# The gate projection of the state-space branch moved into the first steps of the grid attention

### What does this kernel compute?

```python
p = h @ w_in                              # q, k, v, z and the inputs of the SSD branch
q = axial_rope(p[..., :NA_WIDTH]...)      # NA_WIDTH = 512; k likewise
attn = neighbourhood_attention(q, k, v, kc, vc, rpb, rows)     # window and context keys in one softmax
...
cum = jnp.cumsum(dtc * a.reshape(g, e), axis=2)
seg = cum[:, :, :, None] - cum[:, :, None, :]
decay = jnp.exp(jnp.where(lower, seg, -jnp.inf))
m = cb[..., None] * decay * dtc[:, :, None]                    # the mask matrix of a head
y_diag = jnp.einsum("bcijge,bcjgep->bcigep", m, xc)
...
y = y.reshape(bsz, l, SSD_WIDTH) * jax.nn.silu(z)              # z: the gate, 512 columns of p
return rms_norm_2(y, norm_w), h_f, h_b
...
x = x + g1 * (jnp.concatenate([attn, y_ssd], axis=-1) @ w_out)
```

### What does the change do?

- The chunks of z come behind those of k. Of z's 48 products 12 stand in each of steps 0 to 3 of the grid attention (kind Z). ScalarE copies z raw out of PSUM and applies Silu to all of it once, after the last step; VectorE multiplies by the gate after the last step, in one place.
- The two splits that follow the release of z's chunks, and one that follows k's, stand in steps 1, 5 and 7; before, one split stood in step 13 and the two of z ahead of the steps.
- The last part of the k projection (C) stands in the list of the grid attention, in the same place as before. The second transposition of keys (K) uses a bank of the rotating small ones, ahead of step 0, in place of the bank of G and F.
- The steps at which the decays, mask matrices, carried rows, Y and O are issued are other ones (`DECAY`, `CARRIED`, `MIXED`, `WEIGHTED`).
- The operands of the out projection lie in the other half of `acts`, since z still reads the first.

```diff
-DECAY = (1, 2, 4, 5, 7, 8, 10, 11)
-SEGMENTS = [("G", 0), ("G", 1), ("K", 1), ("F", 0), ("G", 2), ("G", 3), ("F", 1), ("G", 4), ("G", 5), ("F", 2), ("G", 6),
-            ("G", 7), ("F", 3)]
-SEGMENT_STEP = {("K", 1): 1, **{("G", h): DECAY[h] - 2 for h in range(1, H)}, **{("F", n): 3 * n + 1 for n in range(4)}}
+DECAY = (0, 1, 5, 6, 8, 9, 11, 12)
+CARRIED = (3, 4, 8, 11)
+SEGMENTS = [("G", 0), ("G", 1), ("F", 0), ("F", 1), ("G", 2), ("G", 3), ("F", 2), ("G", 4), ("G", 5), ("F", 3), ("G", 6), ("G", 7)]
+SEGMENT_STEP = {**{("G", h): DECAY[h] - 1 for h in range(1, H)}, **{("F", n): CARRIED[n] - 2 for n in range(4)}}
+MIXED = (4, 5, 8, 9, 11, 12, 14, 15)
+WEIGHTED = (3, 4, 6, 8, 10, 12, 14)
...
-    first = [("S", 0), ("S", 1), ("G", 0), ("S", 2)]
+    first = [("S", 0), ("S", 1), ("G", 0), ("S", 2), ("C", 1), ("K", 1)]
     steps = []
     for i in range(2 * H):
         steps.append(("P", i))
-        steps.extend(x for x in SEGMENTS if SEGMENT_STEP.get(x) == i)
         if i + 3 < 2 * H:
             steps.append(("S", i + 3))
-        if i - 1 in DECAY:
-            steps.append(("Y", DECAY.index(i - 1)))
-        if i % 2 == 0 and i:
-            steps.append(("O", i // 2 - 1))
+        if i < 4:
+            steps.append(("Z", i))
+        if i in MIXED:
+            steps.append(("Y", MIXED.index(i)))
+        if i in WEIGHTED:
+            steps.append(("O", WEIGHTED.index(i)))
+        steps.extend(x for x in SEGMENTS if SEGMENT_STEP.get(x) == i)
...
-            rows_units(GC["z"], GU["z"], 4, 512, 512, both[:2], 2)
             kc, ku = GC["k"], GU["k"]
...
+            def gate_products(t, part_):
...
+                for k in range(4):
+                    ins = product(gbank(u)[:, :], both[t](4 * part_ + k), tuple(p[:, k, :] for p in w),
+                                  part_ == 0 and k == 0, part_ == 1 and k == 3)
...
             for i in range(2 * H + 1):
+                if i == 5:
+                    gate_rows_out(1)
+                if i - 2 in DECAY:
+                    h = DECAY.index(i - 2)
+                    act.wait_ge(seg_free, SEGMENTS.index(("G", h)) + 1)
+                    act.activation(E[h % 2], E[h % 2], ACT.Exp).then_inc(seg_exp, 1)
...
-                if i == 12:
-                    used(GC["k"] + 1)
+                if i in (4, 6):
+                    used(GC["z"] + i // 2 - 2)
+            for t in range(2):
+                gemm_gone(act, GU["z"] + t)
+            act.activation(sz, sz, ACT.Silu).then_inc(z_act, 1)
             pair_out(3)
...
-                if i in DECAY:
-                    decay(DECAY.index(i))
                 if i - 1 in DECAY:
-                    matrix(DECAY.index(i - 1))
-                if i == 13:
+                    decay(DECAY.index(i - 1))
+                if i - 2 in DECAY:
+                    matrix(DECAY.index(i - 2))
+                if i == 1:
                     used(GC["k"] + 1)
-                if i == 14:
+                if i in (5, 7):
+                    used(GC["z"] + i // 2 - 2)
+                if i == 16:
                     gated_rows(0)
                 if i == 16:
                     gated_rows(1)
```

More of the change, by code:

```diff
@@ L69 @@
          ("qkv", 12, 12, 2), ("moba_o", 4, 4, 2), ("mlp1", 32, 16, 1),
-         ("v", 2, 4, 2), ("xs", 2, 4, 1), ("bc", 2, 4, 1), ("q", 2, 2, 2), ("z", 2, 2, 2), ("k", 2, 6, 1),
+         ("v", 2, 4, 2), ("xs", 2, 4, 1), ("bc", 2, 4, 1), ("q", 2, 2, 2), ("k", 2, 6, 1), ("z", 2, 2, 2),
          ("out", 4, 4, 2), ("glu", 22, 22, 1)]
@@ L86 @@
          ("cum", 1), ("cumcol", 1), ("later", 1), ("xsrow", 4), ("brow", 1),
-         ("state", 2), ("cb", 2), ("nq", 2), ("nk", 1), ("na", 34), ("d2", 4)]
+         ("state", 2), ("cb", 2), ("nq", 2), ("nk", 1), ("na", 35), ("d2", 4)]
 def plan():
@@ L204, in grid_order @@
     for kind, i in first + steps + [("T", 0), ("T", 1)]:
-        if kind in ("S", "P", "T"):
+        if kind in ("S", "P", "T", "K"):
             units[(kind, i)] = n
@@ L408, in program @@
         w_summed = sem("mask_diagonals_summed")
+        z_act = sem("gate_rows_activated")
         w_mat, y_used, nqk_ready = sem("mask_matrix_ready"), sem("mask_matrix_used"), sem("nqk_rotated")
@@ L459, in window_unit @@
             return SU["na"] + unit_w[(kind, i)]
-        seg_bank, y_banks, pair_bank = (gbank(GU["out"]), (gbank(GU["out"] + 1), gbank(GU["out"] + 2)),
-                                        gbank(GU["out"] + 3))
+        seg_bank, y_banks, pair_bank = (gbank(GU["out"]), (gbank(GU["out"] + 1), gbank(GU["out"] + 3)),
+                                        gbank(GU["out"] + 2))
         def segment_out(eng, kind, i):
@@ L570, in _ @@
             sp.dma_start(bias[:, 0:4096], rpb_in).then_inc(rpb_loaded, 16)
-            for name in ("v", "xs", "bc", "q", "z", "k"):
+            for name in ("v", "xs", "bc", "q", "k", "z"):
                 load_all(name)
@@ L1244, in segment_start @@
                 else:
-                    gemm_gone(pe, ku + 2)
+                    gemm_gone(pe, ku + 4)
+            def gate_products(t, part_):
+                u = GU["z"] + t
+                if t == 0:
+                    weights_in(GC["z"] + part_)
+                if part_ == 0:
+                    gemm_start(u)
+                w = slot(GC["z"] + part_, 4, 512)
+                for k in range(4):
+                    ins = product(gbank(u)[:, :], both[t](4 * part_ + k), tuple(p[:, k, :] for p in w),
+                                  part_ == 0 and k == 0, part_ == 1 and k == 3)
+                if part_:
+                    ins.then_inc(gemm_ready, 1)
+                elif t:
+                    ins.then_inc(down_used, 1)
             def grid_work(kind, i):
@@ L1252, in grid_work @@
                     if i == 8:
-                        pe.wait_ge(seg_free, SEGMENTS.index(("K", 1)) + 1)
+                        gemm_gone(pe, ku + 5)
+                        small_gone(pe, window_unit("K", 1))
                     small_start(u)
@@ L1265, in grid_work @@
                     if i == 0:
-                        gemm_gone(pe, ku + 5)
+                        gemm_gone(pe, GU["z"])
                     elif i % 2 == 0:
@@ L1281, in grid_work @@
                 elif kind == "K":
-                    segment_start(kind, i)
                     pe.wait_ge(nqk_ready, 3)
-                    for at, src_ in key_pieces(i):
-                        ins = pe.transpose(seg_bank[:, at:at + P], src_, ident)
-                    ins.then_inc(seg_ready, 1)
+                    flip(window_unit(kind, i), key_pieces(i))
+                elif kind == "C":
+                    cols_unit(kc + i, ku + 5, (0, 1), (1, 1), of=grid_pair)
+                elif kind == "Z":
+                    gate_products(i // 2, i % 2)
                 elif kind == "F":
@@ L1295, in grid_work @@
                     if i == 0:
-                        for u in (ku + 3, ku + 4):
+                        for u in (ku + 5, GU["z"] + 1):
                             gemm_gone(pe, u)
@@ L1320, in _ @@
                 grid_work(kind, i)
-            cols_unit(kc + 1, ku + 5, (0, 1), (1, 1), of=grid_pair)
             for kind, i in steps_w[:-1]:
@@ L1328, in out_chunk @@
                 w = slot(GC["out"] + 2 * g + half, 4, 512)
-                for t, lhs in enumerate(rows_of(1, 4 * g)):
+                for t, lhs in enumerate(rows_of(0, 4 * g)):
                     u = GU["out"] + 2 * half + t
@@ L1773, in _ @@
                 small_empty(SU["xsrow"] + n, dst)
[L1774 to L1779, removed]
             small_empty(SU["brow"], Bcr[:, :, :, :].rearrange("p a b c -> p (a b c)"))
@@ L1802, in pair_out, with gate_rows_out @@
                 act.wait_ge(pair_ready, p + 1)
-                copy(acts[:, 1, 0, p * T:(p + 1) * T], pair_bank[:, 0:T]).then_inc(out_hi, 1)
+                copy(acts[:, 0, 0, p * T:(p + 1) * T], pair_bank[:, 0:T]).then_inc(out_hi, 1)
+            def gate_rows_out(t):
+                empty(GU["z"] + t, sz[:, t, :])
             for i in range(2 * H + 1):
+                if i == 5:
[4 more added lines that the diff above has]
+                    act.activation(E[h % 2], E[h % 2], ACT.Exp).then_inc(seg_exp, 1)
                 if i < 2 * H:
@@ L1811, in _ @@
                         .then_inc(small_free[u % 4], 1)
[L1812 to L1815, removed]
                 if i == 1:
                     context_keys(1)
+                    pair_empty(window_unit("K", 1), pair(nkT, 1))
+                    used(GC["k"] + 1)
+                if i == 3:
+                    gate_rows_out(0)
                 if i == 14:
@@ L1825, in _ @@
                         .then_inc(small_free[u % 4], 1)
-                if i == 2:
-                    segment_out(act, "K", 1)
-                    copy(pair(nkT, 1), seg_bank[:, :].rearrange("p (a b) -> p a b", a=2)).then_inc(seg_free, 1)
                 if i in (6, 10):
                     pair_out(i // 4 - 1)
-                if i == 12:
```

(38 more changed lines are left out.)

### What does the profiler show before the change?

One profiled execution on the slowest core, in us unless ns is written; L12 is line 12 of the kernel. 1 busy time (PEld: TensorE's weight loads), 2 busy tenths in 40 slices (PEclk: granted clock), 3 DMA queues, 4 the chain that ended last, 5 costly groups with the idle time before them and its releaser, 6 DMA issues. The chain is left out here.

```text
span 1011.2 us, 14855 instructions
## 1 busy us (share of the span) xinstructions
PE 978.2 (97%) x5836; PEld 836.7 (83%) x5836; DVE 696.0 (69%) x997; ACT 511.3 (51%) x686; POOL 55.2 (5%) x73
## 2 busy tenths in 40 slices
PE   7989999999999999999999999999998989999997
PEld 4568899988978877899998987888865779999996
DVE  2576658999755665657778565456688587777775
ACT  2465565445446655544445563554444354444443
POOL 0210000000001200000001010000010000000000
PEclk9999999999999999999999999999999999999999
DMA  9122566767756633668887552234101336555541
GB/s 364 61 98 98 216 255 219 280 227 270 260 189 213 225 118 120 225 242 329 297 326 290 197 220 94 92 130 144 42 1 42 130 141 213 183 181 184 183 178 42
DMA packets 28943, 185.05 MB, mean 183 GB/s; under 512 B 3680, under 2 KB 4384, under 8 KB 9312
## 3 DMA queue, kind: packets, MB, share of 16 engines
q1 hardware_dynamic: 23472, 155.54, 42.6%
q0 software_dynamic: 4416, 28.31, 7.5%
q10 hardware_dynamic: 1008, 0.55, 0.2%
HBM read 181.76 MB, written 2.62 MB: 182 GB/s over the span
## 5 line engine op out<-in xcount | busy, mean ns | idle before, releaser
L1950 DVE TENSOR_TENSOR split<-raw,split 128x2048 fp32r<-128x2048 f32 x122 | 279.6, 2292 | 179.7 <-ACT split L1414 178.2
L1414 ACT ACTIVATE split<-raw 128x2048 fp32r<-128x2048 f32 x121 | 231.4, 1912 | 242.1 <-PE bank L710 224.9
L708 PE MATMUL bank<-acts,split 128*128 128x256 f32 (+1 forms) x960 | 278.5, 290 | 2.5 <-DVE acts L1990 1.4
L710 PE MATMUL bank<-acts,split 128*128 128x256 f32 (+1 forms) x960 | 276.7, 288 | 0.0
L709 PE MATMUL bank<-acts,split 128*128 128x256 f32 (+1 forms) x960 | 276.7, 288 | 0.0
L708 PE MATMUL bank<-split,acts 128*128 128x512 f32 (+1 forms) x544 | 211.1, 388 | 1.4 <-DVE split L1950 1.0
L709 PE MATMUL bank<-split,acts 128*128 128x512 f32 (+1 forms) x544 | 208.7, 384 | 0.0
L710 PE MATMUL bank<-split,acts 128*128 128x512 f32 (+1 forms) x544 | 208.6, 383 | 0.0
L708 PEld LDWEIGHTS bank<-acts,split 128*128 128x128 f32 x960 | 183.8, 191 | 10.0 <-issue 3.4
L709 PEld LDWEIGHTS bank<-acts,split 128*128 128x128 f32 x960 | 183.8, 191 | 3.6 <-issue 0.2
L710 PEld LDWEIGHTS bank<-acts,split 128*128 128x128 f32 x960 | 183.8, 191 | 1.9
(11 more groups left out here) (254 smaller groups left out, 1062.5 us busy)
## 6 DMA issues: line engine op xcount, KB each, us to landing
raw<-w_mlp SPq DMA_DIRECT2D x64, 1024.0 KB, 4.8
raw<-w_glu SPq DMA_DIRECT2D x22, 1024.0 KB, 4.8
bias<-w_ada POOLq DMA_DIRECT2D x14, 1024.0 KB, 6.7
raw<-w_qkv SPq DMA_DIRECT2D x12, 1024.0 KB, 5.1
arena<-w_glu_down SPq DMA_DIRECT2D x22, 512.0 KB, 3.3
work<-w_ada POOLq DMA_DIRECT2D x10, 1024.0 KB, 5.9
raw<-w_mla_o SPq DMA_DIRECT2D x4, 1024.0 KB, 5.1
raw<-w_moba_o SPq DMA_DIRECT2D x4, 1024.0 KB, 4.8
```

Of the source, the lines that this page charges most:

```text
L708: pe.matmul(out_, a[0], b[0], start=first, stop=False)
L710: return pe.matmul(out_, a[1], b[0], start=False, stop=last)
L1414: return act.activation(out_, in_, ACT.Copy)
L1950: v.tensor_tensor(split[:, c % 2, 1, 0:n], raw[:, c % 2, 0:n], split[:, c % 2, 0, 0:n].bitcast(F32), ALU.subtract).then_inc(lo_ready, 1)
```

### How fast was the old version?

| | before |
|---|---|
| median of 3 runs | 1012.58 us |
| lowest, highest | 1011.62, 1012.66 us |
| the profiled execution's own time | 1013.08 us |
| its span | 1011.2 us |
| TensorE matmuls (PE) busy | 978.2 us (97%) |
| VectorE (DVE) busy | 696.0 us (69%) |
| ScalarE (ACT) busy | 511.3 us (51%) |
| GpSimd (POOL) busy | 55.2 us (5%) |
| granted TensorE clock | 0.999 |

### What was expected?

TensorE bounds the kernel ahead of the grid attention; inside its steps TensorE and VectorE bound each other by turns. Sum: -11.0 + 10.8 + 0.8 = +0.6 us, giving 1013.2 us, 8 times in 10 between 1008.5 and 1017.5.

### What happened to the run time?

The edit hardly moved the run time (+0.47%).

| | before | changed |
|---|---|---|
| median | 1012.66 us (5 runs) | 1017.12 us (5 runs) |
| lowest, highest | 1011.62, 1013.10 us | 1015.89, 1019.09 us |
| ratio to before, 95% interval | | 1.0047, 1.0032 to 1.0061 |
| the profiled execution's own time | 1013.08 us | 1015.89 us |
| its span | 1011.2 us | 1014.1 us |

The profiled execution of the changed kernel is the fastest of its five, so the trace shows 2.9 us (of span) of the 4.5 us between the medians; the other 1.6 us are not in it. So a trace is read here for the stretch, and a time as the median.

A forecast was written before the change was run, and what follows sets the result against it.

The forecast's parts named there:

- no change that matters: Whole kernel: time within 0.2% of before, chance 0.31; the point forecast was 1013.2 us.
- Faster and slower: Whole kernel: the two other outcomes, faster with chance 0.35 and slower with chance 0.34.
- 11.0 us leave the stretch ahead of the grid attention: Ahead of the grid attention: z's 48 products of 512 columns, 0.23 us each, leave for steps 0 to 3.
- TensorE's work stays: From 690 to 800 us: only filled idle time of TensorE can be gained, 4.2 us.
- the steps grow by 10 to 11 us: Grid attention steps, followed from the first transposition at 728.05: they grow by about what is saved ahead of them.
- two more splits of 2.29 us each: Grid attention steps: VectorE takes two more weight splits into them, 2.29 us each, against the gain.
- six of eight decays and mask matrices: Late grid attention steps: VectorE still owes these after z's steps, so late steps stay VectorE's; no separate size.
- the holes at the pairs and at the split of step 13 close: TensorE's holes in the steps: strongest way to faster, 3.5 of 4.2 us come back, ending at 1009 us.
- Silu and the gate behind the last step: Behind the last step: Silu and two gate products of 0.69 us, partly under the out projection, some 1 us more.
- z deepens the hole of VectorE behind the k projection: Behind the last of the k projection: VectorE's largest hole, 4.30 us, lies where TensorE is busy; z deepens it.

### Why was the prediction right in its range and wrong in its size?

The forecast was no change that matters, 1013.2 us with a range from 1008.5 to 1017.5 us. The kernel took 1017.12 us, slower by 0.47% (0.32% to 0.61%). That is 4.5 us more where 0.6 us had been forecast, and 0.4 us inside the range; that the range held it is in part luck, since the cause below is not in the sum. Faster and slower had been given about the same chance.

The main cause: the changed kernel makes VectorE late for TensorE in two ways, and TensorE's idle time in the grid attention, from its first logits to the transposition of the SSD rows, rose from 4.17 to 8.13 us.

- Three splits of weights, two more than before, stand in VectorE's and ScalarE's queues inside the steps.
- The products of decays and carried rows are issued last in their step, behind products with mask matrices and weighted values, so that VectorE waits for them and then brings the next probabilities late. Putting them ahead of these, and nothing else, gave 2.7 us (1017.12 to 1014.40 us, ratios to before of 1.0047 and 1.0015 with intervals that do not touch), 2.29 us of it seen in the traces.

With these products ahead, cutting the three splits to 16 of 2048 columns, so that z and part of the out projection come from what the buffers held, gave another 3.8 us (1014.40 to 1010.56 us). The two add up to 6.6 us, more than the 4.5 us lost; the rest, about 2 us, is what the change would bring without them, part of it by the absence of the split that the kernel before has there too. That both take part is shown; their shares depend on which goes first. With the products left last, cutting the same splits took only 0.8 us off the time (1016.30 us, intervals that overlap), though it took 2.5 us off the idle time in the trace. The clock fell there to half behind one of the holes that were left.

Point by point:

- Forecast: 11.0 us leave the stretch ahead of the grid attention, where TensorE is the bound. Right. The grid attention begins 11.87 us earlier; 0.95 us of that was there before z's place is reached, since the transposition ahead of it begins at 682.15 instead of 683.10 us.
- Forecast: TensorE's work stays, so the gain can be idle time only, 4.2 us at most. Right: TensorE's busy time went from 978.2 to 977.5 us. But the argument bounds the gain alone; nothing bounds new idle time.
- Forecast: the steps grow by 10 to 11 us. This is the step that failed. From the transposition of step 0 to that of step 15 they grew from 54.97 to 67.89 us, by 12.92 us, and 0.43 us came ahead of them with the transposition of the keys. The forecast followed the steps with bare durations, and took a hole of VectorE for harmless where TensorE is busy. But a VectorE that waits can be late afterwards: it now stands 2.87 us in front of the decay of head 5 while TensorE works in step 8, and TensorE then waits 1.29 us for it in step 10; with the product issued earlier both went. (A longer wait of VectorE, 4.75 us in front of the decay of head 2, is not shown to cost: with the product issued earlier it became waits of 1.85 and 2.87 us, and the holes of steps 6 to 8 stayed.) The position of the decay products at the end of the step, visible in the diff, is not named in the prediction.
- Forecast: two more splits of 2.29 us each stand in the steps. Named, but the 10 to 11 us by which the steps were to grow are no more than z's own products, so nothing was left for them. They stand in VectorE's queue ahead of the work that TensorE waits for: with the split in step 1 cut alone, TensorE's hole of 1.60 us there vanished.
- Forecast: after z's steps VectorE still owes six of eight decays and mask matrices, so late steps stay VectorE's. Right in the place, not in the reason: the late holes, 1.29 us in step 10 and 1.88 us in step 14, became none and 1.10 us with VectorE's work the same and its input issued earlier. Whether what is left is too much work is open.
- Forecast: the holes at the pairs and at the split of step 13 close. The one at the split (0.56 us) and those of 0.2 to 0.7 us ahead of it closed. The hole of 0.99 us in front of the transposition of step 14 did not; it grew to 1.88 us, and others of 1.60, 0.80, 0.62, 1.48 and 1.29 us opened.
- Forecast: Silu and the gate behind the last step cost about 1 us. From the last transposition of probabilities to that of the SSD rows it was 8.07 us before and 9.51 after, 1.44 us more. About 0.8 us of this are products with the mask matrix of the last head, which moved behind that transposition, and 0.39 us a gap of TensorE with no releaser in the trace. No gap of TensorE goes back to Silu, though VectorE waited 1.39 us for it.
- Forecast: z deepens the hole of VectorE behind the k projection. It is now 7.19 us, in front of a split; 5.50 us of it stay with this split cut. Yet z as such was a help: with z back ahead of k and the new order kept, the kernel took 1022.52 us, and TensorE's hole in step 1 was 4.34 us instead of 1.60. Part of the 5.4 us by which it is slower than the changed kernel are falls of the clock, which the changed kernel's trace does not have.

Not settled: of the 4.5 us between the medians the trace of the changed kernel, its fastest run, shows 2.9. Falls of the clock may make part of the other 1.6 us, but that is not shown: two of its five runs have a mean clock of 0.998 and the others 0.999, and with the decay products put ahead the runs at 0.998 were no slower than those at 0.999. The change also gave the SSD heads' work new steps and new banks; only the place of the decay and carried-row products within a step was tried alone. Whether the splits can be placed in the steps for less was not tried.

### What carries over to other kernels?

Moving independent products into a stretch with holes helps only if their side work, here splitting their weights on in-order engines that the stretch waits for, fits there too; price it on those engines and not on the one that gains. When two engines feed each other step by step, issue what the other engine waits for ahead of what nobody waits for, and do not take a wait of the second engine for harmless because the first is busy: it can come back two steps later, as the wait of 2.87 us here did. Remove two such causes together as well as one by one, since either can hide what the other costs.

### What did the runs show of the hardware?

TensorE's clock can fall to half behind a hole of less than 2 us. The traces of the changed kernel, of the three with splits cut and of the one with z put back hold eight holes of 1.87 to 1.95 us in the grid attention. Behind four of them the granted clock was below 1.00 in the next four rows of 1 us, with 0.50 in the two in the middle: behind 1.95 us with the three splits cut and with z put back, and behind 1.87 us with one split and with two splits cut. One such fall cost 1.69 us. Behind the other four, among them the one of 1.88 us in the changed kernel, the clock stayed at 1.00, so the hole alone does not decide it. With z put back the clock also fell inside the hole of 4.34 us, after 734 us, and stood at half until 741 us; the whole stretch had a clock of 0.94. The Trainium skill, "TensorE: Matmul & The Clock Gate", section "What's actually happening", has these two levels, 1.2 and 2.4 GHz, and none between; the rows agree, with 0.50 in whole rows and values between only in rows at the edges of a fall.
